# Eight-core hybrid encoder block: halo and first tile share one pass of the mixer, weights are cast from HBM to HBM, x and the conv source get new layouts

**Profiler page.** One profiled execution on the slowest core, in us unless ns is written; L12 is line 12 of the kernel. 1 busy time (PEld: TensorE's weight loads), 2 busy tenths in 40 slices (PEclk: granted clock), 3 DMA queues, 4 the chain that ended last, 5 costly groups with the idle time before them and its releaser, 6 DMA issues.

```text
span 1730.4 us, 25513 instructions; the slowest of 8 cores (1703.7 to 1730.4 us)
## 1 busy us (share of the span) xinstructions
PE 1483.0 (86%) x7992; PEld 667.5 (39%) x7992; DVE 903.8 (52%) x1755; ACT 861.7 (50%) x1376; POOL 488.4 (28%) x413
## 2 busy tenths in 40 slices
PE   1137649789999899999999999999999999999997
PEld 1123214344444344444444344434444444444443
DVE  2033332564358633865277634864377536863772
ACT  1132335564366643764276535673276536662861
POOL 1000014553025400532035301541045202530560
PEclk9568869899999999998999999999999999999999
DMA  9967346998985337543564447543754446434542
GB/s 212 183 200 159 57 82 109 203 180 211 205 221 196 131 141 202 171 153 138 146 200 147 146 144 200 168 150 122 200 176 152 144 156 186 162 102 168 163 156 96
DMA packets 126116, 278.47 MB, mean 161 GB/s; under 512 B 55200, under 2 KB 84768, under 8 KB 101664
## 3 DMA queue, kind: packets, MB, share of 16 engines
q1 hardware_dynamic: 68256, 253.25, 46.0%
q0 software_dynamic: 57728, 23.60, 12.5%
HBM read 241.18 MB, written 40.89 MB: 163 GB/s over the span
## 4 chain that ended last, share of the span: by engine, by line
PE 50%; ACT 15%; DVE 14%; issue 10%; DMA 7%; SPq 2%; POOL 1%; DVEq 0%; ACTq 0%; POOLq 0%
PE ps L403 33%; PE ps L521 15%; ACT mx L557 3%; ACT bb L640 2%; DVE acc L787 2%; DMA ring<-w_out 2%; SPq L904 2%; DVE acc L791 2%; DMA ring<-w_in 1%; ACT acc L638 1%; DVE xb L690 1%; PE ps L469 1%; ACT L568 1%; DVE cu L763 1%; ACT y L608 1%
## 5 line engine op out<-in xcount | busy, mean ns | idle before, releaser
L403 PE MATMUL ps<-y,ring 128*128 128x512 bf16 (+1 forms) x3680 | 839.8, 391 | 60.0 <-DVE y L690 27.8
L403 PEld LDWEIGHTS ps<-y,ring 128*128 128x128 bf16 x3680 | 366.4, 101 | 519.4 <-issue 168.5
L863 POOL TENSOR_TENSOR acc<-acc,bb 128x510 f32<-128x510 f32 x176 | 223.6, 1271 | 951.6 <-DVE acc L787 945.8
L521 PE MATMUL ps<-g,ring 128*128 128x512 bf16 x1408 | 310.7, 379 | 0.0
L842 POOL TENSOR_TENSOR g<-acc 128x510 bf16<-128x510 f32 x176 | 223.3, 1271 | 6.9 <-ACT acc L535 6.7
L521 PEld LDWEIGHTS ps<-g,ring 128*128 128x128 bf16 x1408 | 137.9, 98 | 166.3 <-issue 0.9
L690 DVE SCALAR_TENSOR_TENSOR y<-xb,vecs_s,st_r 128x512 bf16<-128x512 f32 (+1 forms) x144 | 90.6, 702 | 174.9 <-ACT st_r L571 174.9
L557 ACT ACTIVATE mx<-xb 128x512 bf16<-128x512 f32 (+1 forms) x208 | 106.3, 590 | 126.1 <-PE ps L403 97.7
L403 PE MATMUL ps<-mx,ring 128*128 128x512 bf16 (+1 forms) x576 | 133.4, 398 | 36.7 <-DVE acc L787 21.5
L638 ACT ACTIVATE acc<-ps,vecs_s 128x510 f32<-128x510 f32 x176 | 137.3, 780 | 39.0 <-PE ps L403 28.6
L535 ACT ACTIVATE acc<-acc 128x510 f32<-128x510 f32 x176 | 112.7, 640 | 62.7 <-POOL acc L863 62.2
(11 more groups left out here) (73 smaller groups left out, 962.4 us busy)
## 6 DMA issues: line engine op xcount, KB each, us to landing
ring<-scr SPq DMA_DIRECT2D x167, 1024.0 KB, 5.8
scr<-ring SPq DMA_DIRECT2D x23, 1024.0 KB, 9.0
ash<-a SPq DMA_DIRECT2D x128, 135.0 KB, 6.2
xb<-xT SPq DMA_DIRECT2D x32, 512.0 KB, 6.9
outT<-xb SPq DMA_DIRECT2D x64, 256.0 KB, 6.8
ring<-w_up POOLq DMA_DIRECT2D x44, 256.0 KB, 12.9
ring<-w_in POOLq DMA_DIRECT2D x4, 1024.0 KB, 34.1
ring<-w_down POOLq DMA_DIRECT2D x4, 1024.0 KB, 16.9
```

The costliest lines, as they stand in the source:

```text
L403: mm = pe.matmul(out, lhsT, rhs, start=(i == 0), stop=(i == len(pairs) - 1))
L521: mm = pe.matmul(psb[b][:, :], rv[:, c, i * 128:(i + 1) * 128], g[:, f0 + c, :], start=f0 + c == 0, stop=f0 + c == NFC - 1)
L863: pool.tensor_tensor(out=ag[:, 2:TT], in0=ag[:, 2:TT], in1=bbuf[jj % 2][:, 2:TT], op=ALU.add).then_inc(p_add, 1)
```

**Starting point.**

- time, median of 2 runs: 1727.07 us (1722.93 to 1731.2)
- profiled execution: 1732.18 us, span of its slowest core (core 2) 1730.4 us
- spans of the eight cores: 1703.7 to 1730.4 us, granted clock 0.920 to 0.935
- PE busy: 1483.0 us, 86%
- DVE, ACT, POOL busy: 903.8 us (52%), 861.7 us (50%), 488.4 us (28%)
- DMA: 278.47 MB, 55200 of 126116 packets under 512 B

**Task.**

```
y  = rms_norm(h, mix_norm_g)
z  = y @ w_in + b_in                        # (B,S,1024) @ (1024,2048): a_val, a_gate, b_u, b_v of 512 each
A  = silu(layer_norm(causal_dwconv31(a_val * sigmoid(a_gate))))
Bm = gelu(b_u) * (W_s_tril @ layer_norm(gelu(b_v)) + b_s)       # per block of 128 positions, 8 heads
h  = h + concat[A, Bm] @ w_out              # 1024 x 1024
y2 = rms_norm(h, ffn_norm_g)
g, v = split(causal_dwconv3(y2 @ w_up))     # 1024 -> 2 x 2816
h  = h + (silu(g) * v) @ w_down             # 2816 -> 1024
return rms_norm(h, final_norm_g)            # x: (4, 8192, 1024) float32
```

**Change tried.** A new order of the first stages runs the mixer of tile 1 and of the halo side by side: each input and output projection unit is used for both while it is in its slot, and the halo has buffers of its own, in space that the FFN uses later. Of the halo, from the conv on, only 2 columns are computed, the conv by VectorE (`hconv`) with no shift DMA. Both of tile 2's first two projections and its norm also come ahead of the first FFN. The host lays out the weights by unit and x by tile, so that every partition of a transfer is contiguous, and packs small constants. Units 0 to 3 are cast into the ring as before; units 4 to 22 are cast from HBM to HBM into `scr`, 13 of them when the first shift has landed and 6 during the first FFN, and are loaded from there at each use. `a` and `ash` become channel-chunk innermost, so that the conv's moving operand steps by 8 bytes.

```diff
...
+def late_len(ti):
+    return 2 if ti == 0 else TT
+def norm_len(which, ti):
+    return late_len(ti) if which == "g2" else tile_len(ti)
+def turn(ti):
+    return 1 - ti if ti < 2 else ti
...
+def start_order():
+    order = load_x(1) + load_x(0)
+    n1, n0, n2 = norm_order("g1", 1), norm_order("g1", 0), norm_order("g1", 2)
+    order += [n1[0], n0[0], n1[1], n0[1], n1[2], n1[3], n0[2], n0[3], ("wsm",)]
+    order += [("in", 1, 0), ("in", 0, 0), ("bsp",), ("in", 0, 1), ("cev", 0), ("in", 1, 1), ("shift", 1), ("keep",), ("diag",)]
+    order += load_x(2)
+    order += [("in", 1, 2), ("in", 0, 2), ("invv", 1), ("invv", 0), ("vln", 1), ("vln", 0), n2[0], n2[1]]
+    order += [("sp", 1), ("hconv",), ("sp", 0), ("cev", 1)] + [("conv", 1, ch) for ch in range(4)]
+    order += [("st2", 1), ("st2", 0), ("lna", 1), ("lna", 0), n2[2], n2[3]]
+    order += [("out", 1, 4), ("out", 0, 4), ("out", 1, 5), ("out", 0, 5)]
+    m1, m0 = norm_order("g2", 1), norm_order("g2", 0)
+    order += [m1[0], m0[0], ("in", 2, 0), m1[1], m0[1], m1[2], m1[3], m0[2], m0[3], ("in", 2, 1), ("shift", 2)]
+    return order
...
-    xT = dt("xT", [D, HALO + TOK], F32, kind="ExternalInput").ap()
-    w_in = dt("w_in", [D, 2048], F32, kind="ExternalInput").ap()
-    w_out = dt("w_out", [D, D], F32, kind="ExternalInput").ap()
-    w_up = dt("w_up", [D, 2 * DFF], F32, kind="ExternalInput").ap()
-    w_down = dt("w_down", [DFF, D], F32, kind="ExternalInput").ap()
+    xs_d = dt("xs", [128, KD * (HALO + TOK)], F32, kind="ExternalInput").ap()
+    w_all = dt("w_all", [NUNIT, 128, SLOT_EL], F32, kind="ExternalInput").ap()
...
-        a = sb("a", [128, 4, 31 + TT], BF16)
-        ash = sb("ash", [128, 16, TT + 28], BF16)
+        a = sb("a", [128, 31 + TT, 4], BF16)
+        ash = sb("ash", [128, 4, TT + 28, 4], BF16)
...
+        xh = xbuf[0][:, 0:2, :].rearrange("p a (k t) -> p (a k) t", t=HALO)
+        sq2 = g[:, 0:8, :]
+        y1_h = g[:, 8:10, :].rearrange("p a (k t) -> p (a k) t", t=HALO)
+        mx_h = g[:, 10:12, :].rearrange("p a (k t) -> p (a k) t", t=HALO)
+        vln_h = g[:, 12:13, :]
+        a_h = g[:, 13, :].rearrange("p (t c) -> p t c", c=4)
...
                 elif kind == "st2":
                     ti = stage[1]
-                    T = tile_len(ti)
-                    for ch in range(4):
-                        pe.wait_ge(*free_of(("conv", ti, ch)))
-                    group(("mean", ti), [(ones5[:], y1[:, ch, 0:T]) for ch in range(4)], bank(("mean", ti))[:, 0:T])
-                    group(("msq", ti), [(ones5[:], y1[:, 4 + ch, 0:T]) for ch in range(4)], bank(("msq", ti))[:, 0:T])
+                    T = late_len(ti)
+                    if ti == 0:
+                        pe.wait_ge(d_hconv, 5)
+                    else:
+                        for ch in range(4):
+                            pe.wait_ge(*free_of(("conv", ti, ch)))
...
+                        dve.scalar_tensor_tensor(out=a_h[:, :, e] if ti == 0 else a[:, 30:30 + T, e], in0=bank(label)[:, 0:T],
+                                                 scalar=vcol(C_BIN + e), in1=cu_of(ti)[:, e, :], op0=ALU.add, op1=ALU.mult).then_inc(rsem(label), 1)
...
+                elif kind == "hconv":
+                    for i in range(2):
+                        dve.tensor_tensor(out=hc_t[:, i, :, :], in0=a_h[:, HALO - 32 + i:HALO - 1 + i, :].rearrange("p t c -> p c t"),
+                                          in1=taps_f, op=ALU.mult).then_inc(d_hconv, 1)
+                    dve.wait_ge(d_hconv, 2)
+                    dve.tensor_reduce(out=hc_s, in_=hc_t, op=ALU.add, axis=mybir.AxisListType.X).then_inc(d_hconv, 1)
+                    dve.wait_ge(d_hconv, 3)
+                    dve.tensor_tensor(out=cc_h, in0=hc_s.rearrange("p i c -> p c i"),
+                                      in1=vecs[:, C_CB:C_CB + 4].unsqueeze(2).to_broadcast([128, 4, 2]), op=ALU.add).then_inc(d_hconv, 1)
+                    dve.wait_ge(d_hconv, 4)
+                    dve.tensor_copy(out=yc_h[:, 0:4, :], in_=cc_h)
+                    dve.tensor_tensor(out=yc_h[:, 4:8, :], in0=cc_h, in1=cc_h, op=ALU.mult).then_inc(d_hconv, 1)
...
+            def cast(u):
+                pool.dma_start(out=scr[u, :, 0:unit_cols(u)], in_=w_all[u, :, 0:unit_cols(u)]).then_inc(w_ready[u], 16)
+            for u in range(NSLOT):
+                pool.dma_start(out=ring[u][:], in_=w_all[u]).then_inc(w_cast[u], 16)
+            pool.memset(a[:, 30 + TT, :], 0.0).then_inc(p_zero, 1)
             for stage in order:
                 kind = stage[0]
-                n = use_no.get(stage)
-                while n is not None and loaded < min(n + NSLOT, len(uses)):
-                    u = unit_of(uses[loaded])
-                    if first_use[u] == loaded:
-                        if loaded >= NSLOT:
-                            pool.wait_ge(*unit_read(loaded - NSLOT))
-                            pool.wait_ge(w_kept[loaded % NSLOT], kept[loaded - NSLOT])
-                        for dst, src in load_pairs(u, loaded % NSLOT):
-                            pool.dma_start(out=dst, in_=src).then_inc(w_cast[loaded % NSLOT], 16)
-                    loaded += 1
+                if kind == "shift" and stage[1] == 1:
+                    pool.wait_ge(s_shift, 16 * 16)
+                    for u in range(NSLOT, 17):
+                        cast(u)
+                if kind == "up" and stage[1] == 1 and 4 <= stage[2] < 10:
+                    cast(17 + stage[2] - 4)
...
+                while n is not None and n >= 2 and loaded < min(n + NSLOT, len(uses)):
                     u = unit_of(uses[loaded])
                     slot = loaded % NSLOT
-                    if first_use[u] == loaded:
-                        sp.wait_ge(w_cast[slot], filled[loaded])
-                        sp.dma_start(out=scr[u], in_=ring[slot][:]).then_inc(w_kept[slot], 16)
+                    sp.wait_ge(*unit_read(loaded - NSLOT))
+                    if loaded < 2 * NSLOT:
+                        sp.wait_ge(w_kept[slot], 16)
+                    if u < NSLOT:
+                        sp.wait_ge(w_kept[u], 16)
                     else:
-                        sp.wait_ge(*unit_read(loaded - NSLOT))
-                        if kept[loaded - NSLOT]:
-                            sp.wait_ge(w_kept[slot], kept[loaded - NSLOT])
-                        sp.wait_ge(w_kept[first_use[u] % NSLOT], kept[first_use[u]])
-                        sp.dma_start(out=ring[slot][:], in_=scr[u]).then_inc(w_full[slot], 16)
+                        sp.wait_ge(w_ready[u], 16)
+                    sp.dma_start(out=ring[slot][:, 0:unit_cols(u)], in_=scr[u, :, 0:unit_cols(u)]).then_inc(w_full[slot], 16)
                     loaded += 1
+                if kind == "keep":
+                    for u in range(NSLOT):
+                        sp.wait_ge(w_cast[u], 16)
+                        sp.dma_start(out=scr[u], in_=ring[u][:]).then_inc(w_kept[u], 16)
...
-                    by_chunk = ash[:].rearrange("p (c j) w -> p c j w", j=4)
                     for r in range(4):
                         for j in range(4):
-                            sp.dma_start(out=by_chunk[32 * r:32 * r + 32, :, j, 0:T + 28],
-                                         in_=a[32 * j:32 * j + 32, :, r:r + T + 28]).then_inc(s_shift, 16)
+                            sp.dma_start(out=ash[32 * r:32 * r + 32, j, :, :],
+                                         in_=a[32 * j:32 * j + 32, r:r + T + 28, :]).then_inc(s_shift, 16)
...
+                    kn = 2 if ti else KD
+                    dst = xbuf[ti % NX][:, k:k + 2, :] if ti else xh
+                    sp.dma_start(out=dst, in_=xs_d[:, c0:c0 + kn * T].rearrange("p (k t) -> p k t", t=T)).then_inc(x_in[ti % NX][part], 16)
+                    if ti == 0:
+                        for cdst, csrc in ((vt[:], cvt_d), (small[:, 0:NK], small_d), (tiles[:], tiles_d)):
+                            sp.dma_start(out=cdst, in_=csrc).then_inc(cst, 16)
...
-                                           ash[:, 4 * ch + j, 4 * q:4 * q + T], start=q == 0, stop=q == 7, tile_position=(0, 32 * j))
+                                           ash[:, j, 4 * q:4 * q + T, ch], start=q == 0, stop=q == 7, tile_position=(0, 32 * j))
...
```

More of the change, by code:

```diff
@@ L55, in tile_col @@
     return 0 if ti == 0 else HALO + (ti - 1) * TT
+def late_len(ti):
[4 more added lines that the diff above has]
+    return 1 - ti if ti < 2 else ti
 def norm_order(which, ti):
     return [("sq", which, ti), ("stat", which, ti), ("y", which, ti, 0), ("y", which, ti, 1)]
[L62 to L67, removed]
 def load_x(ti):
-    return [("lx", ti, part) for part in range(4)]
-def stage_order():
[L76 to L80, removed]
+    return [("lx", ti, part) for part in range(4 if ti else 1)]
+def start_order():
[11 more added lines that the diff above has]
+    return order
+def stage_order():
+    order = start_order()
     for ti in range(1, NT + 1):
@@ L88, in stage_order @@
         if ti == 1:
```

(121 more changed lines are left out.)

197 lines of the change are left out of this document (102 added, 95 removed).

**Forecast.** PE was taken to bound the kernel from the second FFN on; the change acts on the chain of landings and short steps before the first FFN. 1727 - 71 - 18 = 1638 us, 8 in 10 between 1603 and 1675.

**Effect.** Run time went up by 3.7%.

| | before | after |
|---|---|---|
| time, median | 1728.76 us | 1792.68 us |
| ratio | | 1.0368 (95% interval 1.0350 to 1.0387) |
| span of the slowest core (core 2 in both) | 1730.4 us | 1792.2 us |
| PE busy | 1483.0 us | 1519.0 us |
| DMA packets, of these under 512 B | 126116, 55200 | 48992, 6976 |

The kernel became 3.7% slower. The chain of waits of the kernel after, with the landmarks of the earlier trace rows (start, length, what): the first input projection, the layer norm's last statistics of tile 1, and the first matmuls of the first FFN.

What follows compares the result with a forecast made beforehand.

Steps and rivals of the forecast that it cites:

- the sign: Whole kernel: faster by over 2% had chance 0.89, within 2% 0.08, slower by over 2% 0.03.
- Norm, projections and the spatial layer norm of tile 1 end near 83 us: Before the first FFN: x, norm and first weights 38 us, then 45 us more; last statistics near 83 us, before at 163.
- From those statistics to the first FFN 63 us as before, and the halo's short steps and tile 2's norm add perhaps 9 us: Between tile 1's last layer norm statistics and the first FFN: 63 us plus perhaps 9, starting the FFN near 155 us.
- Two projections moved ahead and fewer waits shorten the first FFN by 18 us: First FFN: 14 us of matmuls and the 8.5 us y wait leave, 7.7 us of w_up waits shrink; 18 us counted.
- The late arrival that was named as a risk: Before the first FFN: w_out 50 us late behind a slow HBM to HBM cast; with doubled conv, about 1750 us.
- The moving operand in steps of 8 bytes may run at half speed or less, 63 us: Conv on PE, 63.3 us now: double would cost 63 us; a risk no row shows, without its own chance.
- the forecast of 1638 us: Whole kernel: 1727 less 71 us before the first FFN and 18 us in it, giving 1638 us.
- the forecast 155: Start of the first FFN: near 155 us, 71 us earlier than the 226.2 us before.

**Why the forecast missed the sign.**

The main cause of the slower kernel is that tile 2's x load was starved by the casts from HBM to HBM. The change issues 13 casts and the four x loads within 6.4 us and sets the norm of tile 2 ahead of tile 1's spatial product in the order of ACT and PE. The slowest of the four x loads landed 139 us after its issue, ACT waited 132 us for x, and PE did nothing between 86 and 230 us. The casts and the other queue got as many packets (344 and 351 in 75 us), as if each DMA engine took one of each in turn; a cast packet is 32 KB and holds its engine for 4.69 us, an x packet 4 KB and 0.17 us. With nothing changed but a pitch that cuts the casts to 8 KB packets, x was there 71 us sooner, the first FFN started 70 us sooner and the kernel took 1709.9 us instead of 1785 us at the same chip's base. With the packets as they were but 11 of the casts issued after x had landed it took 1714.7 us. What stood ahead of x in its own queue had a part: four stores of weight units had to take turns with the casts first, and the first x packet moved only at 143.3 us. A kernel with these stores behind x, or with tile 2's norm behind tile 1's spatial product, was not run.

The Trainium skill, in DMA: Bandwidth & Descriptors, section Queues, rings and completion order, says that an engine goes round its queues "at *packet* granularity", and that a packet there is typically some 9 to 17 descriptors. The equal counts of packets at 92% and 9% of the time agree with the turns; no run here shows that what the profile counts as a packet is the packet of that page.

Point by point:

- "Norm, projections and the spatial layer norm of tile 1 end near 83 us" held: they ended at 88.2 us, where they had ended at 163.1. Dropping the halo's own pass did bring its 75 us.
- "From those statistics to the first FFN 63 us as before, and the halo's short steps and tile 2's norm add perhaps 9 us" is the step that failed. It priced the norm of tile 2 by its execution and not by the landing it waits for; I had noted that the casts, stores and loads crowd the same engines, and took 18 us for the first FFN instead of more, but gave no landing ahead of it a price. From the statistics to the first FFN it took 223 us instead of 72. With 11 casts held back the last norm ahead of the FFN was done 120 us after the statistics, 36 us until x was there and 83 us behind it, and PE then waited for weights, so that the FFN started another 28 us later.
- "Two projections moved ahead and fewer waits shorten the first FFN by 18 us" had the right sign, and 40.6 us were measured. The 64 matmuls moved ahead are 14 us (10.38 us for 48 at full clock in the trace before), and PE's listed waits behind the first matmul fell from 38 to 12 us. But this is luck in part, bought by the late start, which gave the weights time to land. With the 11 casts held back, small packets and the contiguous layout the FFN started at 203.4 us, waited 37 us for weights and took 202.3 us to the first sum of its output, 10 us less than the 212.4 before: there 18 us was too much.
- The late arrival that was named as a risk was w_out's, 50 us behind a slow cast. It was the right kind of wait at the wrong load: PE waited for no weights ahead of the first FFN, as x was later still.
- "The moving operand in steps of 8 bytes may run at half speed or less, 63 us" was given as a small risk for lack of a row, and it came true: 630 ns for 379, 118.5 us in all for 63.3. But the price was too high. Putting the layout alone back gave 34 us. In the tiles behind the first FFN the conv took 45.4 us more (89.0 for 43.6 us), but the stretch grew by only 16.5 us on the slowest core and 22 us on the median one; the same kernel with held back casts took 20 us less there with the contiguous layout (1259.4 for 1279.7 us). PE had waited there for VectorE anyway, and all its listed waits fell from 62 to 37 us. The rows of PE's waits there, of the kernel before and then of the one after:

```profile
PE ps L403 <- DVE acc L787: 29.4, 12, 4.3
```

```profile
PE ps L448 <- DVE acc L862: 10.1, 9, 1.4
```

and the output projections behind the conv took 88.0 for 96.7 us. So a slower stage of the bound engine hid in part in the waits that follow it.

The two causes explain the sign. With 11 casts held back and the layout put back the kernel took 1687.6 us, 2.0% under the kernel before, and with small packets as well 1681.6 us, which is the same within the intervals. What still lies between that and the forecast of 1638 us can be placed. In the last kernel the first FFN started at 203.4 us instead of the forecast 155, 48 us late, and 37 of these are still the wait for tile 2's x (statistics at 89.9 us, its last squares at 126.6). The FFN then took 8 us more than forecast, with the 37 us in which PE waits for weights: the ring loads were issued behind 16 shift DMAs, whose issue took 48 us while the casts held the engines. (48 and 8 are more than the 44 us that the time lacks: this chip's base is 5 us lower, and the tiles behind took 1258.8 for 1262.6 us on the median core.) The slow issue also needs the contiguous layout, where a shift DMA has four times the packets: beside casts in 32 KB packets the 16 issues took 38.0 us with it and 10.2 us in steps of 8 bytes. So putting the layout back also takes something away.

**What to carry to other kernels.**

A transfer with no slot to wait for can still take the bandwidth from one that the chain waits for: when a bulk copy is issued, count packets and their time on an engine and not only bytes, and let the small urgent load land first or cut the bulk copy's packets. Look also at what stands ahead of the urgent load in its own queue, since it takes the same turns. A norm or a square that is set early in an in-order engine to fill its idle time becomes a gate when its input may land late. And a changed layout is priced by the instructions that read it: a matmul's moving operand and a DVE output pay for wide steps in every tile, while what the layout gave in fewer DMA packets counted where the casts ran. And a gain that is read behind a delay, as in the first FFN here, is to be read again with the delay gone.

**What the runs showed of the hardware.**

- The moving operand of a 32-column bf16 matmul with 512 columns took 379 ns in steps of 2 bytes, 387 ns in steps of 4 and 630 ns in steps of 8 bytes. DVE's bf16 output from a float32 PSUM input took 0.75, 0.79 and 1.36 us in the same three layouts.
- The Trainium skill, in SBUF — State Buffer, section Door 1: The DMA port swizzle, states that steps stay free as long as at least two accesses fall in one 16-byte line, "8 bf16" it says. A step of 8 bytes has two in a line and was not free here, in either engine; the measurement decides.
- Contiguous rows of a cast from HBM to HBM went as 32 KB packets, and a pitch of 64 more elements made them 8 KB, at 101 and 89 GB/s written. The casts lost an eighth, but the other queue moved 60 instead of 28 GB/s. In both, the two queues got as many packets: 344 and 351, and 428 and 424.
- While casts filled the engines, issuing itself slowed for DMAs of many small packets: SyncE took 38.0 and 48 us for 16 shift DMAs of 128 packets of 1,080 bytes each, up to 20.8 us for one, and 29.0 us at 64 packets of 2,160 bytes. It took 10.2 us, 0.6 us each, at 32 packets of 4,320 bytes beside casts, and 10.5 us at 128 packets with no cast running.
